# Expert outputs gated at their exit, in high and low parts, and combined by quads in float32r

## The edit

The slot weights no longer carry the gates: `sT` is a 0/1 matrix in float32r, and the gate of each slot is summed up into a column, `slot_gate`. When a down product leaves its bank, ScalarE multiplies all four blocks by the gate into `y_hi` (float32r), and VectorE writes what rounding left over into `y_lo`. Down products alternate between banks 5 and 6, and a tile's product leaves two tiles later; the turned product moves into the second half of bank 4, so that `up` waits for the `hid` of the tile before. The combine of a quad is sixteen float32r matmuls in one go, once in four tiles. In TensorE's order the combine, the spread and the gather now stand between `up` and `turned`, and `down` of the tile before stands behind `turned`. Left out of the diff: step counts, the semaphore's count, the epilogue of the copies, and two waits in the spread.

```diff
@@ -121,6 +121,7 @@
 PIECES = 4
 QUAD = 4
 NQ = -(-NT // QUAD)
+SPREAD_AT = {1: 0, **{QUAD * q: q for q in range(1, NQ)}}
 PIECE_AT = {at + j: (chunk, j) for chunk, at in zip(range(1, 6), (2, 6, 14, 22, 28)) for j in range(PIECES)}
 
 
@@ -249,6 +250,8 @@
         with ExitStack() as routed:
             tok_hi = sb("tok_hi", [P, NS, KT, P], F32R, routed)
         xn = sb("xn", [P, KT, T])
+        with ExitStack() as combined:
+            y_hi, y_lo = (sb(f"y_{part}", [P, D], F32R, combined) for part in ("hi", "lo"))
         hT = sb("hT", [P, KT, T])
         cst = sb("cst", [P, C_END])
         vecs = sb("vecs", [P, L, R_END])
@@ -336,7 +339,8 @@
         part = sb("part", [P, 2, 2 * P])
         act1 = sb("act1", [P, 2, 2 * CAP])
         hid = sb("hid", [P, 2, 2 * CAP])
-        sT = sb("sT", [P, 2, T])
+        sT = sb("sT", [P, 2, T], F32R)
+        slot_gate = sb("slot_gate", [P, 2])
         placeT = sb("placeT", [NE, 2, T])
         gateT = sb("gateT", [NE, T])
         owners = sb("owners", [NE, 16])
@@ -355,9 +359,8 @@
         spills = sb("spills", [NE, 8])
         nspill = sb("nspill", [NE, 1])
         cumS = sb("cumS", [P, 2 * NE])
-        yS = hT[:, :, :].rearrange("p (a k) t -> p a (k t)", a=2)
         r8 = part[:, :, :].rearrange("p a n -> p (a n)").rearrange("p (b s i j) -> p b s i j", b=4, s=NS, i=EG)
-        owner = sT[:, :, :].rearrange("p a t -> p (a t)").rearrange("p (q e) -> p q e", q=16)
+        owner = s_out[:, :, :, :].rearrange("p d r v -> p (d r v)").rearrange("p (q e) -> p q e", q=16)
         owned = sb("owned", [P, 2, 16])
         rowf = sb("rowf", [P, 3, 16])
         row_up = sb("row_up", [P, 16], U32)
@@ -909,13 +912,15 @@
                 def evacuate_high(i):
 
                     q, j = i // QUAD, i % QUAD
-                    if j == 0 and q > 1:
-                        act.wait_ge(*mixed.at(l, q - 1))
+                    if j == 0:
+                        act.wait_ge(*sT_ready.at(l, q + 1))
+                        if q > 0:
+                            act.wait_ge(*mixed.at(l, q))
                     act.wait_ge(*down_psum.at(l, i + 1))
-                    for c in (2, 3):
-                        ins = act.activation(yS[CAP * j:CAP * j + CAP, q % 2, c * 256:c * 256 + 256],
-                                             B[5][CAP * c:CAP * c + CAP, 0:256], ACT.Copy)
-                    ins.then_inc(ya_ready.sem, 1)
+                    slots = slice(CAP * j, CAP * j + CAP)
+                    for c in range(4):
+                        act.activation(y_hi[slots, c * 256:c * 256 + 256], B[5 + i % 2][CAP * c:CAP * c + CAP, 0:256],
+                                       ACT.Copy, scale=slot_gate[slots, q % 2:q % 2 + 1]).then_inc(ya_ready.sem, 1)
 
                 for i in range(NT):
                     par = i % 2
@@ -929,10 +934,10 @@
                         act.wait_ge(*hid_ready.at(l, i - 1))
                     act.wait_ge(*upT_psum.at(l, i + 1))
                     act.activation(act1[:, par, :].rearrange("p (m n) -> p m n", m=2),
-                                   B[6][:, 0:P].rearrange("p (m w n) -> p m w n", m=2, w=2)[:, :, 0, :],
+                                   B[4][:, 256:256 + P].rearrange("p (m w n) -> p m w n", m=2, w=2)[:, :, 0, :],
                                    ACT.Silu).then_inc(silu_ready.sem, 1)
-                    if i > 0:
-                        evacuate_high(i - 1)
+                    if i > 1:
+                        evacuate_high(i - 2)
                     if i == 1:
                         act.wait_ge(*placeT_psum.at(l, 2))
                         act.activation(placeT[:, SPILL, :], B[7][0:NE, 0:T], ACT.Copy).then_inc(placeT_ready.sem, 1)
@@ -1344,6 +1350,8 @@
                         pe.wait_ge(*spill_up[n % 2].at(l, 32 * (n // 2 + 1)))
                     pe.wait_ge(*hg_even.at(l, PIECES // 2 * (chunk + 1)))
                     pe.wait_ge(*hg_odd.at(l, PIECES // 2 * (chunk + 1)))
+                    if i > 0:
+                        pe.wait_ge(*hid_ready.at(l, i))
                     for k in range(0, KT, 2):
                         for c in range(4):
                             ins = pe.matmul(B[4][CAP * c:CAP * c + CAP, 0:256], hg[:, buf, k + c % 2, c0:c0 + CAP],
@@ -1357,7 +1365,7 @@
 
                     pe.wait_ge(*part_ready.at(l, i + 1))
                     for m in range(2):
-                        ins = pe.matmul(B[6][:, m * 2 * CAP:(m + 1) * 2 * CAP], part[:, i % 2, m * P:m * P + P],
+                        ins = pe.matmul(B[4][:, 256 + m * 2 * CAP:256 + (m + 1) * 2 * CAP], part[:, i % 2, m * P:m * P + P],
                                         cst[:, C_SEL:C_SEL + 2 * CAP], start=True, stop=True)
                     ins.then_inc(upT_psum.sem, 1)
 
@@ -1369,31 +1377,30 @@
                         pe.wait_ge(*down_landed[tile_set(i)].at(l, 16 * (SET_LOADS[tile_set(i)].index(i) + 1)))
                     else:
                         pe.wait_ge(*spill_down[n % 2].at(l, 32 * (n // 2 + 1)))
-                    if i > 0:
-                        pe.wait_ge(*ys_ready.at(l, i))
-                        pe.wait_ge(*ya_ready.at(l, i))
-                    else:
+                    if i > 1:
+                        pe.wait_ge(*ys_ready.at(l, i - 1))
+                    elif i == 0:
                         pe.wait_ge(*cum_ready.at(l, 1))
                     pe.wait_ge(*hid_ready.at(l, i + 1))
                     for m in range(2):
                         for c in range(4):
-                            ins = pe.matmul(B[5][CAP * c:CAP * c + CAP, 0:256], hid[:, i % 2, m * CAP:m * CAP + CAP],
+                            ins = pe.matmul(B[5 + i % 2][CAP * c:CAP * c + CAP, 0:256], hid[:, i % 2, m * CAP:m * CAP + CAP],
                                             w[:, m * D + c * 256:m * D + c * 256 + 256], start=(m == 0), stop=(m == 1))
                     ins.then_inc(down_psum.sem, 1)
 
-                def combine(q, r):
+                def combine(q):
 
                     rows, tiles = quad_rows(q), min(QUAD * q + QUAD, NT)
-                    if r == 0:
-                        pe.wait_ge(*ys_ready.at(l, tiles))
-                        pe.wait_ge(*ya_ready.at(l, tiles))
-                        pe.wait_ge(*sT_ready.at(l, q + 1))
-                    for j in range(2):
-                        ins = pe.matmul(B[r][:, j * T:j * T + T], yS[rows, q % 2, (2 * r + j) * P:(2 * r + j + 1) * P], sT[rows, q % 2, :],
-                                        start=(q == 0 and j == 0), stop=False, skip_group_check=True)
-                    if q == NQ - 1:
-                        ins.then_inc(y_psum.sem, 1)
-                    elif r == 3:
+                    pe.wait_ge(*ys_ready.at(l, tiles))
+                    pe.wait_ge(*sT_ready.at(l, q + 1))
+                    for r in range(4):
+                        for j in range(2):
+                            for y in (y_hi, y_lo):
+                                ins = pe.matmul(B[r][:, j * T:j * T + T], y[rows, (2 * r + j) * P:(2 * r + j + 1) * P], sT[rows, q % 2, :],
+                                                start=(q == 0 and j == 0 and y is y_hi), stop=False, skip_group_check=True)
+                        if q == NQ - 1:
+                            ins.then_inc(y_psum.sem, 1)
+                    if q < NQ - 1:
                         ins.then_inc(mixed.sem, 1)
 
                 def places_turned():
@@ -1432,17 +1440,12 @@
                     if i == 0:
                         spill_counts()
                         places_turned()
-                    if i % QUAD == QUAD - 1 or i == NT - 1:
+                    if i % QUAD == 2 and i > QUAD:
+                        combine(i // QUAD - 1)
+                    if i in SPREAD_AT:
                         if before:
                             pe.wait_ge(*piece_copied(*before))
-                        spread(i // QUAD)
-                    if i > 0:
-                        down(i - 1)
-                    turned(i)
-                    if i > QUAD:
-                        combine((i - 1) // QUAD - 1, (i - 1) % QUAD)
-                    if i == 1:
-                        spills_turned()
+                        spread(SPREAD_AT[i])
                     if i in PIECE_AT:
                         chunk, piece = PIECE_AT[i]
                         pe.wait_ge(*sr_ready.at(l, chunk + 1))
@@ -1450,13 +1453,16 @@
                             pe.wait_ge(*placeT_ready.at(l, 2))
                         else:
                             pe.wait_ge(*piece_copied(*before))
-                        if i >= QUAD - 1:
-                            pe.wait_ge(*sT_ready.at(l, (i + 1) // QUAD))
+                        pe.wait_ge(*sT_ready.at(l, 1 + max(q for at, q in SPREAD_AT.items() if at <= i)))
                         gathered(chunk, piece, B[7])
                         before = chunk, piece
+                    turned(i)
+                    if i > 0:
+                        down(i - 1)
```

(47 more changed lines are left out.)

## The program it belongs to

```python
gate = (one_hot(group) * in_group * p_group)            # (tokens, 32 experts), two of them nonzero
hid  = silu(einsum('bnd,edf->bnef', h, w1)) * einsum('bnd,edf->bnef', h, w3)
y    = einsum('bnef,efd->bnd', hid * gate[..., None], w2)
x    = x + g2 * y
```

## Where the time went without the edit

| | |
|---|---|
| median of 3 runs | 915.58 us (915.28 to 917.74) |
| the profiled execution: its time, its span | 916.67 us, 914.9 us |
| TensorE matmul busy | 833.9 us (91%) |
| VectorE busy, ScalarE busy | 416.7 us (46%), 327.9 us (36%) |
| chain that ended last | TensorE 77%, DMA 11%, VectorE 7%, ScalarE 3% |
| HBM | 376.22 MB read, 413 GB/s over the span |
| combine (line 1392) | 384 records, 101.8 us busy |
| gather (line 1319, tok_hi and tok_lo) | 192 records each, mean 329 ns for tok_hi |
| copies out of the down bank | VectorE 188 of 415 ns, ScalarE 188 of 377 ns |
| slot weights of a quad (lines 1849, 1850) | 0.48 and 0.42 us |
| one tile with a spread and a piece of gather | 6.32 us (line 1360 at 303.87 and again at 310.19) |
| expert loop, first up to last combine, second layer | 663.6 to 903 us |

### Profiler output for the unedited kernel

One profiled execution on the slowest core, in us unless ns is written; L12 is line 12 of the kernel. 1 busy time (PEld: TensorE's weight loads), 2 busy tenths in 40 slices (PEclk: granted clock), 3 DMA queues, 4 the chain that ended last, 5 costly groups with the idle time before them and its releaser, 6 DMA issues.

```text
span 914.9 us, 20453 instructions
## 1 busy us (share of the span) xinstructions
PE 833.9 (91%) x8812; PEld 570.8 (62%) x8812; DVE 416.7 (46%) x889; ACT 327.9 (36%) x722; POOL 137.9 (15%) x140
## 2 busy tenths in 40 slices
PE   4799999997959999999979998998699999999996
PEld 2299656865626666655555985677556666666554
DVE  1349988255303322323264797952543232323225
ACT  2457217142313233322245842442333223323222
POOL 0000100000302231324200002000012222222320
PEclk9799989999979999999998998999799999999998
DMA  9963945949999999999953477364489999999971
GB/s 375 419 223 139 381 184 219 381 171 389 424 417 415 414 412 413 416 412 412 388 225 138 138 276 272 145 271 162 174 347 385 395 416 410 415 416 410 399 278 47
DMA packets 66857, 291.00 MB, mean 318 GB/s; under 512 B 22084, under 2 KB 22564, under 8 KB 40656
## 3 DMA queue, kind: packets, MB, share of 16 engines
q1 hardware_dynamic: 47216, 279.28, 75.7%
q0 software_dynamic: 17728, 9.84, 3.6%
q10 hardware_dynamic: 1824, 0.58, 0.3%
HBM read 376.22 MB, written 1.47 MB: 413 GB/s over the span
## 4 chain that ended last, share of the span: by engine, by line
PE 77%; DMA 11%; DVE 7%; ACT 3%; SPq 1%; issue 1%; ACTq 0%; DVEq 0%
PE bank L1349 16%; PE bank L1021 9%; PE bank L1380 8%; PE bank L1392 7%; PE bank L1258 6%; DMA ring<-in_moe_w 5%; PE bank L1319 5%; PE bank L1360 5%; PE bank L973 4%; DMA later<-in_moe_w 3%; DMA ada<-in_ada 3%; PE bank L1139 2%; PE bank L1041 1%; PE bank L1422 1%; PE bank L1042 1%; PE bank L1162 1%
## 5 line engine op out<-in xcount | busy, mean ns | idle before, releaser
L1891 DVE TENSOR_TENSOR hid<-bank,act 128x64 f32<-128x64 f32 x94 | 21.1, 225 | 253.1 <-ACT act L931 253.1
L923 ACT ACTIVATE part<-bank 128x256 f32<-128x256 f32 x94 | 36.1, 384 | 186.5 <-PE bank L1349 186.3
L1392 PE MATMUL bank<-sT,hT 128*128 128x256 f32 (+1 forms) x384 | 101.8, 392 | 0.0
L1349 PE MATMUL bank<-later,hg 128*32 128x256 f32 x1536 | 94.5, 387 | 7.7 <-DMA later<-in_moe_w 6.2
L1349 PE MATMUL bank<-ring,hg 128*32 128x256 f32 x1472 | 90.3, 386 | 11.0 <-DMA ring<-in_moe_w 7.9
L1883 DVE COPY hT<-bank 32x256 f32<-32x256 f32 x188 | 78.0, 415 | 5.8 <-PE bank L1380 2.5
L1349 PEld LDWEIGHTS bank<-later,hg 128*32 128x32 f32 x1536 | 45.8, 111 | 44.2 <-issue 11.2
L1349 PEld LDWEIGHTS bank<-ring,hg 128*32 128x32 f32 x1472 | 44.3, 111 | 46.5 <-issue 12.2
L916 ACT ACTIVATE hT<-bank 32x256 f32<-32x256 f32 x188 | 70.9, 377 | 6.6 <-PE bank L1380 3.1
L1360 PEld LDWEIGHTS bank<-cst,part 128*128 128x128 f32 x376 | 49.3, 191 | 38.3 <-ACT part L923 25.9
L668 POOL DMA_INDIRECT ring<-in_moe_w,row_up x28 | 28.3, 1010 | 294.4 <-DVE row_down L1828 224.2
(11 more groups left out here) (310 smaller groups left out, 1420.9 us busy)
## 6 DMA issues: line engine op xcount, KB each, us to landing
later<-in_moe_w SPq DMA_DIRECT2D x96, 1024.0 KB, 11.3
ring<-in_moe_w SPq DMA_DIRECT2D x96, 1024.0 KB, 11.4
ring<-in_ada SPq DMA_DIRECT2D x40, 1024.0 KB, 7.8
ring<-in_win SPq DMA_DIRECT2D x14, 1024.0 KB, 9.1
ada<-in_ada SPq DMA_DIRECT2D x8, 1024.0 KB, 15.2
ring<-in_wout SPq DMA_DIRECT2D x8, 1024.0 KB, 7.1
ops<-in_ops POOLq DMA_DIRECT2D x2, 1616.5 KB, 14.0
ring<-in_win_ckv SPq DMA_DIRECT2D x2, 768.0 KB, 8.6
```

Source lines behind the costliest of these rows:

```text
L923: act.activation(part[:, par, :], B[4][:, 0:256], ACT.Copy).then_inc(part_ready.sem, 1)
L1349: ins = pe.matmul(B[4][CAP * c:CAP * c + CAP, 0:256], hg[:, buf, k + c % 2, c0:c0 + CAP], w[c // 2][:, (k + c % 2) * 256:(k + c % 2) * 256 ...
L1392: ins = pe.matmul(B[r][:, j * T:j * T + T], yS[rows, q % 2, (2 * r + j) * P:(2 * r + j + 1) * P], sT[rows, q % 2, :], start=(q == 0 and j ...
```

## A guess before measuring

Transfers and TensorE were taken as nearly level limits, with TensorE pacing late tiles. Tiles 10 to 46 at 183 us against 179, plus a 1 us longer tail, gave 4 us a layer, some hidden: 920 us, between 905 and 931.

## Measured

Run time went up by 4.7%.

The changed kernel takes 960.14 us (median of 4 runs, 956.01 to 960.41) against 915.43 us (median of 4, 914.44 to 917.74). The ratio is 1.0468, with a 95% interval from 1.0445 to 1.0491: slower by 44.7 us. The forecast was 920 us, with 931 us as its upper end.

A forecast was written before the change was run, and what follows sets the result against it.

The forecast's parts named there:

- Plain tiles and quads: Expert loop, late tiles: 4.0 us plain, 5.3 with a combine, 4.4 with a spread; quad 17.7 us against 18.1.
- the lighter combine: Combine of a quad: sixteen float32r matmuls take 1.9 us instead of 3.7, so 1.8 us less for four tiles.
- The tile with spread and gather: Tiles where a gather follows a spread: it must wait for slot weights, taking the tile from 6.3 to about 7.0 us.
- The start of a layer: Expert loop ahead of tile 10: no cost set; only tiles 10 to 46 were summed, 183 us against 179.
- The tail: End of each layer's loop: 1 us longer, since two tiles leave one after the other.
- The next gather waits for VectorE's copy: Behind tile 10: DVE makes four subtractions before copying a gathered piece; next gather waits about 0.8 us, six times a layer.
- The rival: Expert loop: waits are covered, 1.8 us a quad come free, loop ends 8 us sooner, about 901 us; chance of faster 0.29.

## Afterwards

### Why the prediction had the direction and missed the size

The forecast was 920 us, slower by about 4 us a layer; 960.14 us was measured, 44.7 us slower.

The main cause is that tiles with both a spread and a piece of gather now have nothing between the two. The gather writes the bank that VectorE still reads to make the slot weights, so TensorE stands for 1.6 to 1.7 us, and during or within 2 us behind eight of these ten waits its clock falls from 2.4 to 1.2 GHz, for 3.4 to 6.8 us. With four of the five spreads of a layer moved to tiles without a gather, and nothing else changed, the kernel takes 937.46 us: 22.7 of the 44.7 us are this. With idle products put into the wait, which hold the clock up but leave the gather waiting, it takes 951.38 us: 8.8 us come back with the clock, though some half clock was left. The rest of the 22.7 us is the wait and what follows on it. The other 22 us are for the most part new waits where a layer's loop starts and where it ends; they were read from the traces and not undone one by one.

- **Plain tiles and quads: right in kind.** The forecast set 17.7 us for a quad without a gather against 18.1 before, from the lighter combine (1.8 us less) and the copy of `part` that no down product covers any more. Measured are 17.96 and 18.07 us: a plain tile takes 3.89 us (4.0 was set), one with a combine 5.43 (5.3), one with a spread 4.73 (4.4). The gain of the combine is real and is nearly used up by the waits; the eight exits a tile (four on ScalarE and four on VectorE, which bring a down product out of its bank), 0.47 and 0.48 us each, do not set the pace there.
- **The tile with spread and gather: this step failed.** The forecast named the wait and took the tile from 6.3 to 7.0 us, all at full clock. With the clock held up by idle products these tiles measured 7.0 to 7.3 us in the second layer, so the wait was sized about right. In the changed kernel the five measured 7.2, 8.5 and three times 10.3 to 10.4 us. The missing term is the clock: 27.3 us at half clock in the second layer's loop, where the kernel before had none. That a wait of 1.7 us can cost about 3 us more behind it (about 2 net, since the tile behind gets a third of it back) was not in the sum at all.
- **The start of a layer, put at nothing: failed in the second layer.** The forecast summed tiles 10 to 46 alone and took some of the loss to be hidden where the weight loads bind. In the first layer the start is indeed hidden: there TensorE waits for loads ahead of tiles 7 and 8 (4.2 and 6.2 us before, 5.5 us ahead of tile 8 after), and the kernel after is 1.1 us behind at tile 8. In the second layer no wait for a load stands at its start that could hide the loss, and by tile 8 the kernel is 6.4 us behind; with the four spreads moved the lag reaches 10.0 us at tile 11. It begins with the second tile's `up`, which waits 2.22 us for `hid`, because the turned product moved into its bank; the rest is waits for slot weights and for copies of gathered pieces, with 13.2 us of waits of over 0.25 us in tiles 0 to 10 against 3.4 before.
- **The tail: mis-sized.** One microsecond a layer was set. The stretch between the loops grew by 4.9 us and the end by 2.9. Three tiles are still to leave when the last `up` is done, and they leave in a row of 5.9 us; TensorE waits 2.00 and 2.88 us for them. Idle products in these waits brought no gain in time that the runs settle (935.12 against 937.46 us; the intervals of the ratios to the kernel before overlap).
- **The next gather waits for VectorE's copy: right for the tiles that were counted.** Set at 0.8 us six times a layer behind tile 10 (4.8 us), it measured 3.6 us in four waits there in the second layer, and 2.7 us in three more ahead of tile 10, which the sum left out. The copy stands behind VectorE's exits, as the forecast said.
- **The rival (the 1.8 us a quad come free, 901 us): did not come.** Not even with the spreads moved: the tiles behind the start then run as long as before, 0.7 us more over 35 tiles.

In all: with four spreads moved, the traces leave 1.9 us (loop 1), 5.1 (between), 10.7 (loop 2) and 2.9 (end) over the kernel before, 20.6 us; the moved spreads account for 22.7. Idle products in the waits that are left took half clock in each part to what it was before or less, and the kernel still took 935.12 us, so these 20 us are for the most part waits. What share each wait has was not tried by undoing it.

### What to carry to other kernels

When a change reorders an engine's program, go tile by tile through every combination of the optional steps, and not only through the common tile: here the common tile came out 0.34 us shorter, and four tiles in forty-seven made half of the loss. A wait on the engine that paces a loop has two prices, its length and the clock behind it, and the second was seen here in windows of a microsecond around the wait. Waiting that is unavoidable is better placed beside independent work of the same engine; moving four spreads a layer by one or two tiles gave back 22.7 us. And look at what stands ahead of a copy on the engine that makes it: the exits set no pace in a plain tile, but they held up the copies that TensorE waits for.

### What the runs showed of the hardware that was not expected

In the second layer's loop of the changed kernel, the granted clock went to 1.2 GHz during a wait of 1.68 us between stretches of work, and stayed there for some 6.8 us, in which TensorE was busy in nearly every window. The length of the wait alone does not tell which wait does this. In the same loop a wait of 1.61 us (tile 4) brought no fall. In the kernel before with added waits of 1.1 us this loop kept 2.4 GHz, but in the first layer's loop one such wait, of 1.14 us, was followed by 3.4 us at 1.2 GHz. The Trainium skill, page "TensorE: Matmul & The Clock Gate", section "A second HAM failure mode: psum-queue depth-cycling", tells of a kernel whose TensorE idled briefly and often between groups of products and swung between the two levels. This trace agrees: 27.3 us at half clock in a loop whose longest wait is 2.2 us. Work of no use can thus pay: eighty idle products over the program made it 8.8 us faster.
